# Five shared page buffers, three state buffers and 24 picks inside the sample stage of a hybrid decoder step

**Trace summary.** How to read it: one execution, slowest core, us unless ns; L and a number is a source line. 1 busy time by engine, 2 the same in 40 slices (tenths; PEclk the granted TensorE clock), 3 DMA queues, 4 the chain that set the end, 5 groups by cost and what they waited for, 6 DMA issues and landing times. The chain is left out here.

```text
span 3744.9 us, 31875 instructions
## 1 busy us (share of the span) xinstructions
PE 3153.1 (84%) x10192; PEld 1837.7 (49%) x10192; DVE 2580.5 (69%) x5319; ACT 760.9 (20%) x1800; POOL 1231.5 (33%) x1037
## 2 busy tenths in 40 slices
PE   8898388789791978866898666999999999999995
PEld 4486344355451534422554455555555555555552
DVE  2213776887698645920767995788778888788886
ACT  1101122432212213500222154111111111111112
POOL 0001433243333222200333474444434444334432
PEclk9799689669995987667999888999999999999997
DMA  4234568779953564553897149999999999999996
GB/s 144 92 128 148 211 225 310 276 261 404 369 183 132 208 254 162 198 181 112 352 393 271 40 101 236 400 411 412 413 415 406 410 416 416 413 415 414 411 411 245
DMA packets 330634, 1067.35 MB, mean 285 GB/s; under 512 B 129379, under 2 KB 156643, under 8 KB 244067
## 3 DMA queue, kind: packets, MB, share of 16 engines
q0 software_dynamic: 95728, 687.91, 46.2%
q1 hardware_dynamic: 229346, 368.98, 27.8%
q10 hardware_dynamic: 5392, 8.42, 0.6%
HBM read 1015.95 MB, written 49.27 MB: 284 GB/s over the span
## 5 line engine op out<-in xcount | busy, mean ns | idle before, releaser
L260 POOL DMA_INDIRECT lk_rows<-in_expert_uv,lk_ids x640 | 957.4, 1496 | 1804.5 <-DVE lk_sums L301 1707.0
L270 DVE SCALAR_TENSOR_TENSOR lk_rows<-lk_rows,lk_z_rows 128x1024 f32<-128x1024 f32 x648 | 779.3, 1221 | 272.5 <-DMA lk_rows<-in_expert_uv,lk_ids 216.0
L301 DVE SCALAR_TENSOR_TENSOR lk_sums<-lk_rows,lk_weights,lk_sums 128x1024 f32<-128x1024 f32 x647 | 830.2, 1283 | 38.3 <-DVE lk_sums L301 1.4
L2141 PE MATMUL ps<-ex_a,ex_v 128*128 128x384 f32 x2048 | 678.9, 491 | 44.8 <-DVE accT L2176 27.0
L2128 PE MATMUL ps<-zT_C,ex_u 128*128 128x384 f32 x2048 | 669.1, 488 | 29.5 <-DMA ex_u<-in_expert_uT 27.5
L2141 PEld LDWEIGHTS ps<-ex_a,ex_v 128*128 128x128 f32 x2048 | 389.2, 191 | 329.9 <-DVE accT L2176 43.0
L2128 PEld LDWEIGHTS ps<-zT_C,ex_u 128*128 128x128 f32 x2048 | 389.6, 191 | 303.6 <-DMA ex_u<-in_expert_uT 27.6
L278 ACT ACTIVATE lk_weights<-lk_weights 128x2 f32<-128x2 f32 x324 | 65.9, 203 | 1610.4 <-DVE lk_rows L270 1610.1
L2176 DVE TENSOR_TENSOR accT<-accT,ps 128x384 f32<-128x384 f32 x248 | 127.1, 548 | 78.7 <-PE ps L2141 78.7
L283 ACT ACTIVATE lk_weights<-lk_weights,lk_gates 128x1 f32<-128x1 f32 x640 | 153.5, 286 | 10.5
L2038 PE MATMUL ps<-ga_onehot_i,ga_onehot_j 128*128 128x128 f32 x768 | 98.4, 286 | 23.9 <-POOL ga_onehot_i L2007 9.7
(11 more groups left out here) (581 smaller groups left out, 3846.2 us busy)
## 6 DMA issues: line engine op xcount, KB each, us to landing
ex_u<-in_expert_uT SPq DMA_DIRECT2D x128, 512.0 KB, 15.6
ex_v<-in_expert_v SPq DMA_DIRECT2D x128, 512.0 KB, 13.0
gate_scratch<-ga_stage SPq DMA_DIRECT2D x6, 4096.0 KB, 23.4
ex_gates<-gate_scratch SPq DMA_DIRECT2D x128, 192.0 KB, 9.3
w_merge_A<-in_w_merge SPq DMA_DIRECT2D x8, 1792.0 KB, 7.2
w_merge_B<-in_w_merge SPq DMA_DIRECT2D x8, 1792.0 KB, 11.2
w_merge_C<-in_w_merge SPq DMA_DIRECT2D x8, 1792.0 KB, 11.1
lk_rows<-in_expert_uv,lk_ids POOLq DMA_INDIRECT x640, 11.1
```

What stands on the lines that cost most here:

```text
L260: pool.indirect_dma_start(out=self.slot[:, s, :], out_offset=None, in_=self.a["expert_uv"], in_offset=bass.IndirectOffsetOnAxis(ap=index, ...
L270: self.nc.vector.scalar_tensor_tensor(out=u, in0=u, scalar=1.0, in1=self.z[:, t % 2, :], op0=ALU.mult, op1=ALU.mult, accum_out=self.w[:, t ...
L301: self.nc.vector.scalar_tensor_tensor(out=total, in0=v, scalar=w, in1=total, op0=ALU.mult, op1=ALU.add).then_inc(self.added, 1)
L2141: last = nc.tensor.matmul(ps[:, HB + m % FB, 0:DENSE], V[:, s, m * P:(m + 1) * P], A[:, s, :], start=(c == 0), stop=(c == GC - 1))
```

**Old kernel.**

| quantity | value |
|---|---|
| median of three executions | 3738.5 us |
| profiled execution, its own time | 3746.76 us |
| span of its trace | 3744.9 us |
| granted TensorE clock, mean | 0.892 |
| TensorE matmul busy | 3153.1 us, 84% |
| VectorE busy | 2580.5 us, 69% |
| ScalarE busy | 760.9 us, 20% |
| GpSimd busy | 1231.5 us, 33% |
| DMA moved | 1067.35 MB, 285 GB/s on average |
| sample stage | from 1601 us to about 1785 us of the span |
| expert stage | from about 2330 us to about 3711 us |

**Computes.**

```python
def hybrid_layer(x, pos, ret_fn, att_fn, ...):
    z = rms_norm(x, g_mix)
    rq, rk, rv, aq, ak, av, ga, gb = jnp.split(z @ w_in, IN_SPLITS, axis=-1)
    ...
    r_out, r_state = ret_fn(rq, rk, rv, log_decay)      # samples: state*gamma + k (x) v, then q @ state
    ...
    a_out = att_fn(aq, ak, av, lam)                     # samples: softmax over 512 paged keys + their own
    ...
    m = jax.nn.sigmoid(ga) * (r_out @ w_br_ret) + jax.nn.sigmoid(gb) * (a_out @ w_br_att)
    h = x + m @ w_out
    z2 = rms_norm(h, g_ffn).reshape(B * L, D)
    ... peer(z2)                                        # added to h

def peer(z, w_query, sub_keys, expert_u, expert_v):
    ...
    u = jnp.take(expert_u, ids, axis=0)                 # ids: 128 picks per token
    act = jax.nn.gelu(jnp.einsum('thkd,td->thk', u, z), approximate=False) * gate
    v = jnp.take(expert_v, ids, axis=0)
    return jnp.einsum('thk,thkd->td', act.astype(z.dtype), v)
```

**Modification.** Keys and values now share one ring of five buffers: the keys of sample b use entry b, the values entry 8 + b, modulo five. The states have three buffers. SyncE issues three states and three sets of keys at the start, then keys and states in turn, then all the values. Beside it, one batch of picks (two picks) is taken with each of the eight states, and four batches after the exponentials, on VectorE and ScalarE, with their gathers on GpSimd. These 12 batches are then missing from the rest that the expert stage takes. The mathematics and the number of picks are unchanged.

```diff
+    BESIDE_STATES, BESIDE_VALUES = 1, 4
+    PR, SR = 5, 3
...
-        state = sb("state", [P, 2, RH, RDV])
+        pages = [sb(f"pages{u}", [P, NPAGE * AH * PAGE]) for u in range(PR)]
+        state = sb("state", [P, SR, RH, RDV])
-        kpg = sb("key_pages", [P, 2, NPAGE, AH, PAGE])
-        vpg = sb("value_pages", [P, 2, NPAGE, AH * ADV])
...
             def states(b):
-                if b >= 2:
-                    sp.wait_ge(state_used[b % 2], b // 2)
-                    sp.wait_ge(stored[b % 2], 16 * (b // 2))
+                if b >= SR:
+                    sp.wait_ge(state_used, b - SR + 1)
+                    sp.wait_ge(stored[b % SR], 16 * (b // SR))
...
             def keys(b):
-                if b >= 2:
-                    sp.wait_ge(s_used, b - 1)
+                if b >= PR:
+                    sp.wait_ge(s_used, b - PR + 1)
...
             def values(b):
-                if b >= 2:
-                    sp.wait_ge(v_used, b - 1)
+                n = NS + b
+                if n - PR < NS:
+                    sp.wait_ge(s_used, n - PR + 1)
+                else:
+                    sp.wait_ge(v_used, n - PR - NS + 1)
...
-            for b in range(NS):
-                states(b)
-                keys(b)
-                if 1 <= b <= 2:
-                    values(b - 1)
-            for b in range(2, NS):
+            states(0)
+            keys(0)
+            states(1)
+            keys(1)
+            states(2)
+            keys(2)
+            for b in range(3, NS):
+                keys(b)
+                states(b)
+            for b in range(NS):
                 values(b)
...
             nc.gpsimd.memset(pz[:, :, :], 0.0).then_inc(zeroed, 1)
+            look.on_pool(pool, BESIDE_STATES * NS + BESIDE_VALUES)
...
         def _(act):
             for b in range(NS):
+                look.on_act(act, BESIDE_STATES)
                 act.wait_ge(state_new, b + 1)
...
                                  accum_out=st[:, 6:7]).then_inc(exped, 1)
+            look.on_act(act, BESIDE_VALUES)
...
         def _(dve):
             for b in range(NS):
+                look.on_dve(dve, BESIDE_STATES)
                 dve.wait_ge(s_state[b % SR], 16 * (b // SR + 1))
...
             nc.vector.tensor_copy(pnT[:, :], ps[0:NS, 1, 0:R]).then_inc(p_kept, 1)
+            look.on_dve(dve, BESIDE_VALUES)
             dve.wait_ge(summed, 1)
```

More of the change, by code:

```diff
@@ L384, in build @@
             if p is C:
-                sample_phase(nc, a, ps, ident, mem, p, rows_s, lam)
+                sample_phase(nc, a, ps, ident, mem, p, rows_s, lam, look)
             merge_phase(nc, a, ps, mem, p, ahead, p is C, lookup)
@@ L1118, in _, with sample_phase @@
             nc.scalar.activation(st[:, 2, :, :], st[:, 1, :, :], ACT.Sqrt).then_inc(root, 1)
-def sample_phase(nc, a, ps, ident, mem, half, rows_s, lam):
+def sample_phase(nc, a, ps, ident, mem, half, rows_s, lam, look):
     J = NS * RH
     R = 2 * J
+    BESIDE_STATES, BESIDE_VALUES = 1, 4
+    PR, SR = 5, 3
     with Scope(nc) as ctx:
@@ L1132, in sem @@
             return ctx.sem("sa_" + n)
+        pz = sb("probs_padded", [P, NPAGE, NS * (R + 8)])
         rT, aT = half.columns(half.r, NT, NS), half.columns(half.a, NT, NS)
@@ L1137, in sample_phase @@
         s_rows = sem("rows_loaded")
-        state = sb("state", [P, 2, RH, RDV])
+        pages = [sb(f"pages{u}", [P, NPAGE * AH * PAGE]) for u in range(PR)]
+        kpg = [x[:, :].rearrange("p (g h n) -> p g h n", g=NPAGE, h=AH) for x in pages]
+        vpg = [x[:, :].rearrange("p (g n) -> p g n", g=NPAGE) for x in pages]
+        state = sb("state", [P, SR, RH, RDV])
         qz = sb("q_padded", [P, J * J])
@@ L1145, in sample_phase @@
         kT = sb("att_kT", [P, AH, NS])
-        kpg = sb("key_pages", [P, 2, NPAGE, AH, PAGE])
-        vpg = sb("value_pages", [P, 2, NPAGE, AH * ADV])
         sc = sb("scores", [R, PAST + 1])
         pr = sb("probs", [R, PAST + 1])
-        pz = sb("probs_padded", [P, NPAGE, NS * (R + 8)])
         pn, pnT = sb("probs_self", [R, NS]), sb("probs_self_T", [NS, R])
@@ L1158, in sample_phase @@
         s_tab, s_pt = sem("tables_loaded"), sem("page_table_loaded")
-        s_state, state_used, stored = ([sem(f"state_{n}{u}") for u in range(2)] for n in ("loaded", "used", "stored"))
-        k_in = [sem(f"key_pages{u}") for u in range(2)]
-        v_in = [sem(f"value_pages{u}") for u in range(2)]
+        s_state, stored = ([sem(f"state_{n}{u}") for u in range(SR)] for n in ("loaded", "stored"))
+        state_used = sem("states_used")
+        page_in = [sem(f"pages_loaded{u}") for u in range(PR)]
         zeroed, q_turned, q_kept = sem("padding_zeroed"), sem("q_turned"), sem("q_kept")
@@ L1188, in states @@
             def states(b):
-                if b >= 2:
-                    sp.wait_ge(state_used[b % 2], b // 2)
-                    sp.wait_ge(stored[b % 2], 16 * (b // 2))
-                sp.dma_start(state[:, b % 2, :, :], a["state"][b].rearrange("h k v -> k h v")).then_inc(s_state[b % 2], 16)
+                if b >= SR:
+                    sp.wait_ge(state_used, b - SR + 1)
+                    sp.wait_ge(stored[b % SR], 16 * (b // SR))
+                sp.dma_start(state[:, b % SR, :, :], a["state"][b].rearrange("h k v -> k h v")).then_inc(s_state[b % SR], 16)
             def page(b, pg):
@@ L1197, in keys @@
             def keys(b):
-                if b >= 2:
-                    sp.wait_ge(s_used, b - 1)
+                if b >= PR:
+                    sp.wait_ge(s_used, b - PR + 1)
                 for pg in range(NPAGE):
-                    sp.dma_start(kpg[:, b % 2, pg, :, :],
+                    sp.dma_start(kpg[b % PR][:, pg, :, :],
                                  a["cache_kT"][ds(page(b, pg), 1)].rearrange("o p h n -> p (o h) n")
-                                 ).then_inc(k_in[b % 2], 16)
+                                 ).then_inc(page_in[b % PR], 16)
             def values(b):
-                if b >= 2:
-                    sp.wait_ge(v_used, b - 1)
-                for pg in range(NPAGE):
-                    sp.dma_start(vpg[:, b % 2, pg, :],
-                                 a["cache_v"][ds(page(b, pg), 1)].rearrange("o p n -> p (o n)")).then_inc(v_in[b % 2], 16)
-            for b in range(NS):
-                states(b)
-                keys(b)
-                if 1 <= b <= 2:
-                    values(b - 1)
-            for b in range(2, NS):
+                n = NS + b
[3 more added lines that the diff above has]
+                    sp.wait_ge(v_used, n - PR - NS + 1)
+                for pg in range(NPAGE):
+                    sp.dma_start(vpg[n % PR][:, pg, :],
+                                 a["cache_v"][ds(page(b, pg), 1)].rearrange("o p n -> p (o n)")).then_inc(page_in[n % PR], 16)
+            states(0)
[7 more added lines that the diff above has]
+                states(b)
+            for b in range(NS):
                 values(b)
@@ L1228, in _ @@
             for b in range(NS):
+                look.on_act(act, BESIDE_STATES)
                 act.wait_ge(state_new, b + 1)
-                act.dma_start(a["o_ret_s"][b].rearrange("h k v -> k h v"), state[:, b % 2, :, :]
-                              ).then_inc(stored[b % 2], 16)
+                act.dma_start(a["o_ret_s"][b].rearrange("h k v -> k h v"), state[:, b % SR, :, :]
+                              ).then_inc(stored[b % SR], 16)
             act.wait_ge(r_out, 1)
@@ L1239, in _ @@
                                  accum_out=st[:, 6:7]).then_inc(exped, 1)
+            look.on_act(act, BESIDE_VALUES)
             act.wait_ge(a_mean, 1)
             nc.scalar.activation(ost[:, 2, :], ost[:, 1, :], ACT.Sqrt).then_inc(a_root, 1)
-            for u in range(2):
-                act.wait_ge(stored[u], 16 * (NS // 2))
+            for u in range(SR):
+                act.wait_ge(stored[u], 16 * len(range(u, NS, SR)))
         @block.tensor
@@ L1259, in read_states @@
                     j = b * RH + h
-                    last = nc.tensor.matmul(ps[0:J, 4, 0:RDV], qz[:, j * J:(j + 1) * J], state[:, b % 2, h, :],
+                    last = nc.tensor.matmul(ps[0:J, 4, 0:RDV], qz[:, j * J:(j + 1) * J], state[:, b % SR, h, :],
                                             start=(j == 0), stop=(j == J - 1))
-                last.then_inc(r_out if b == NS - 1 else state_used[b % 2], 1)
+                last.then_inc(r_out if b == NS - 1 else state_used, 1)
             pe.wait_ge(q_kept, 1)
@@ L1273, in _ @@
                 last.then_inc(kv_ready, 1)
-                pe.wait_ge(k_in[b % 2], 16 * NPAGE * (b // 2 + 1))
+                pe.wait_ge(page_in[b % PR], 16 * NPAGE * (b // PR + 1))
                 for h in range(AH):
                     j = b * AH + h
-                    last = nc.tensor.matmul(ps[0:R, 5, :], qb[:, j * R:(j + 1) * R], kpg[:, b % 2, :, h, :],
+                    last = nc.tensor.matmul(ps[0:R, 5, :], qb[:, j * R:(j + 1) * R], kpg[b % PR][:, :, h, :],
```

(10 more changed lines are left out.)

**After the run.** Run time went down by 1.7%.

The changed kernel took 3678.2 us (median of four executions, 3674.44 to 3679.96) against 3739.16 us before (a fourth execution has joined the three of the start): a ratio of 0.9833, 95% interval 0.9816 to 0.985, so 61 us less.

A forecast was written before the change was run, and what follows sets the result against it. The prediction took late loads, not bandwidth, to bound the sample stage and TensorE, not the DMA, the expert stage. Sum: 3738.5 - 35 - 28 = 3675.5 us; predicted 3676 us, 8 times in 10 between 3650 and 3705 us.

The forecast's parts named there:

- Held up by the distance between a buffer coming free and its next load having landed, not by bandwidth: Sample stage, 1601 to 1785 us: loads landing late after a buffer comes free limit it, at 140 and 119 GB/s.
- About 40 us of the stage go, the loop falls to 10 us per sample: Sample stage: of 50 us in which TensorE idles about 40 go, the loop falling from 14.3 to some 10 us per sample.
- The picks just fit, I charge 5 us for collisions: Sample stage: with the picks, 4 MB per sample take about 10 us at 412 GB/s and just fit; 5 us charged.
- The expert stage gives back 28 us: Expert stage: without 24 picks, TensorE stays the floor and only its waits shrink, giving back 28 us.
- the 43: Expert stage: TensorE's waits, 27 us for late accumulations and 16.3 us near the end; two thirds expected back.
- The net of the picks: Both stages: 28 us given back by the expert stage, less 5 us charged for collisions in the sample stage.
- The way to a slower time that I named: Sample stage: picks awaiting gathers hold VectorE's state update and TensorE, stage about 45 us longer, time about 3768 us; slower 0.04.

**Why the total was right and two of its steps were wrong.**

The prediction was 3676 us and the kernel took 3678.2 us. That is partly luck: two terms were off by nearly 30 us each, in opposite directions. The new buffers gave 67 us where I had counted 40, and the picks in the sample stage cost 34 us where I had counted 5.

**The main cause.** The change is faster because key pages are no longer issued behind a state load that waits for its buffer, and because values can be loaded ahead. With the new buffers alone, and no picks in the sample stage, that stage falls from 180.5 to 113.2 us and the kernel takes 3674.2 us, as little as the whole change. Of these 67.3 us, 43.9 us come from the order alone: the kernel before, with each sample's keys issued ahead of its state and nothing else changed, took 3699.9 us. SyncE's waits in front of its state loads, behind which the keys stood, fell from 54.1 to 12.4 us with it, and TensorE's waits for key pages from 36.5 to 4.4 us. The other 23 us are the values and the third state buffer. The matmuls on values, which with the old buffers come in pairs with waits between them, take 45.9 us in that kernel and 30.0 us with the new buffers, where the loads of values run ahead: 16 us. Going back to two states costs 7.5 us. The number of page buffers isn't the point: four shared ones, as many as before, give a stage of 113.8 us.

**"Held up by the distance between a buffer coming free and its next load having landed, not by bandwidth": right.** The kernel before moved 140 and 119 GB/s there with the DMA engines under half busy, and TensorE waited 36.5 us for key pages and 11.5 us for value pages. The Trainium skill ("Perfetto Trace Analysis", section "Optimization Strategy", on consistent bubbles) says that the same gap repeating can mean too few buffers for the next tile. The trace has that gap, seven waits for key pages of 36.5 us together, but here the larger part of it was order and not buffers. I had put the whole of it down to five page buffers and three states.

**"About 40 us of the stage go, the loop falls to 10 us per sample": mis-sized, it is 67 us and 7.34 us.** I counted only the idle time of TensorE, of which 47 us went and not 40, and left its busy time as it was. But the matmuls got faster too. Before, TensorE was busy 121 us of the stage at a mean granted clock of 0.74; with the new buffers alone it is busy 101 us at 0.89. One sample's eight key matmul records took 5.12 us when they came after a wait of 5.4 us, and 3.65 us when nothing had been waited for. Over the stage, the median record of a key matmul went from 1014 to 592 ns. So about 20 us of the 67 are the clock, which is granted at one of two levels, 1.2 and 2.4 GHz, and 47 us are idle time. The Trainium skill ("TensorE: Matmul & The Clock Gate", part 1 on the HAM clock gate) describes these two levels and says that the engine is throttled by default and that activity lifts it; the trace agrees, with a granted clock of 0.96 in the stretch where TensorE worked 52.8 of 55 us, and of 0.75 where, before the change, it worked 67.4 of 103 us.

**"The picks just fit, I charge 5 us for collisions": wrong, they cost 34 us.** I put 4 MB per sample against 412 GB/s, got 10 us, and took that as room. It was room for a loop of 10 us, but the loop could run at 7.34 us, and then 4 MB need more than it has. An estimate from these numbers is 8 times 2.8 us, 23 us; the trace has the part up to the first matmul on values 22 us longer, and the values another 12 us. Adding the picks to the new buffers made the stage 34.3 us longer (113.2 to 147.5 us), and adding them to the old buffers made it 34.1 us longer, although the DMA engines were only 0.44 busy there without them and 0.64 with them. In both the cost is late pages and a lower clock: TensorE's waits for pages rose from 0.7 to 27.3 us with the new buffers and from 48 to 77 us with the old ones, its busy time by 7 and 5 us. Gathers of the same size without any work on VectorE or ScalarE brought 29.6 us of it. In the changed kernel the page loads landed 12.4 us after their issue in the median, against 3.3 us with the new buffers alone. The Trainium skill ("DMA: Bandwidth & Descriptors", section "Issuing engines are not separate DMA queues") says that transfers started by different engines run on the same 16 DMA engines and interleave; the trace agrees, with the gathers of GpSimd and the page loads of SyncE together at 406 GB/s and a share of 1.04.

**"The expert stage gives back 28 us": right in direction and near in size, 34 us, with a gap in the mechanism.** I wrote that TensorE is the floor and that only its waits on a late VectorE could go. These waits did go (27.0 to 12.8 us and 16.3 to 9.6 us), but that is 21 us of the 43, half and not two thirds. The largest part of the rest is TensorE's busy time in the stage, which fell from 1339 to 1330 us for the same matmuls; the granted clock of its stretch near the end went from 0.79 to 0.87, so I put these 9 us down to the clock again. Nor does VectorE's own work explain the waits by itself. Putting 48 instructions back, as much vector work as the 24 picks have, cost the stage 3.4 us; putting their 24 MB back as plain loads cost 37.4 us. How the bytes cost it is shown only in part. The waits for late accumulations came back in neither run (13.8 and 14.4 us, against 27.0 us before the change), and with the plain loads some 15 us of the 37.4 are waits for TensorE's own operands, whose loads SyncE issues too. Whether it takes the gathers and their vector work together to make VectorE late stays open.

**The net of the picks was forecast as a gain of some 23 us (28 less 5), and it is nothing.** The old kernel with picks took 3743.6 us against 3742.8 us without. The change took 3678.2 us and its buffers without picks 3674.2 us, a difference about as large as the executions of one kernel scatter. The picks are moved from one place where TensorE feels their bytes to another: 34 us out of the expert stage, 34 us into the sample stage.

**The way to a slower time that I named (gathers hold up the samples until the stage is 45 us longer) was real in its outcome, not in its path.** The stage grew by 34 us, taken from a gain of 67 us. But I had VectorE's state update hold up TensorE, and no matmul waited for it, neither in the changed kernel (one weight load did, for 0.8 us) nor with the picks beside the old buffers. The pages themselves came late. I also wrote that gathers and pages share the queues; the profile of the changed kernel's stage has the gathers' 25 MB on one queue and the loads' 21 MB on another, busy on the same 16 DMA engines for 42.0% and 39.5% of the time.

**What to carry to other kernels.**

When a loop waits for a load, look at what stands in front of that load in its queue before adding buffers: one swapped line in the issue order gave 43.9 us here, a fifth page buffer no more than scatter. "The engines are under half busy" is no room for more transfers if the present ones are waited for; ask what the added bytes do to their landing time, and compare with the speed the loop will have after the change, not before. And time each half of a two-part change by itself: here the sum hid that one half gave everything and the other nothing.

**What the runs showed that was not expected.**

- The 24 picks cost the same in both stages, about 34 us, in the sample stage with old and with new buffers. At the 412 GB/s of the expert stage their 24 MB take 58 us; there TensorE, busy 97% of the middle of the stage, doesn't let more of it be gained. That the two sides come out equal looks like chance; no run tested another number of picks.
- A wait costs more than its length: the key matmuls behind a wait of 5.4 us took 5.12 us, those without one 3.65 us, so this sample lost another 1.5 us in the matmuls.
- The stages between, 541 us long, didn't react: in all ten kernels they took between 540.2 and 543.1 us, whichever stage held the 12 batches.
